# Block 1's head: compressed-bias products spread between modulation slabs, distance-bias flips behind the gate products, and two gates in two column groups

## The chip, the core and the metric

The kernel runs on one NeuronCore of a Trainium2 chip. TensorE (PE in the profile) does matrix products into eight PSUM banks, VectorE (DVE) and ScalarE (ACT) read and write them, SyncE (SP) issues most of the transfers. Every engine runs its own instruction stream and waits on semaphores. The metric is the device time of one execution in microseconds; the median of several runs counts.

## The reference

Two transformer blocks run one after the other on 256 tokens of 1024 channels, all in float32. The change lies at the start of the first one:

```python
mod = jnp.dot(jax.nn.silu(c), w_ada[l]) + b_ada[l]          # 6 x 1024 modulation values
sh1, sc1, gt1, sh2, sc2, gt2 = jnp.split(mod, 6)
h = rmsnorm(x, g_pre_mix[l]) * (1.0 + sc1) + sh1
z = jnp.dot(h, w_in[l])                                     # 3360 columns
(q_m, k_m, v_m, o_m, i_m, f_m, q_a, kc_a, ..., g_a) = jnp.split(z, split_at)
# i_m, f_m: 4 columns each, the two gates of the mLSTM (+ b_gates)
# g_a: 24 columns, branch gates of the sparse attention
y_m = mlstm(...)                       # gates i_m, f_m
y_a = nsa(..., rel_bias)               # distance bias by T5 bucket, for 8 heads
```

The attention adds a bias by query-key distance in two places: to the scores of 256 x 256 keys (from `rel_bias`, one 256-wide row set for each of 8 heads), and to the scores against 15 compressed keys. Behind the attention come a mixture of 32 experts and the second block; they aren't changed.

## The kernel before, in words

Each engine has a function for block 1 that writes out its order by hand. Block 1's weights come as slabs of 1 MB (1024 x 256) into eight slots of a ring. SP issues them in the order of `EARLY`: eight slabs of w_ada (j = 0 to 7), then w_in slabs with pairs of w_ada between. SP waits for `early_used` of the slab eight places earlier before it refills a slot.

**Modulation.** `modulation(p)` on PE multiplies silu(c) with slabs 2p and 2p + 1 of w_ada. It works in four column groups of 32 columns: eight contraction chunks go to groups 0 to 3 in turn (L949), into bank 6 or 7. DVE copies the bank (`modulation_rows`, L634), and `modulation_columns(p)` (L958) sums the groups and turns 4 x 128 values into columns of bank 4. Modulation 0 to 3, that is 2048 values, is what h needs. When the last column product is done, `ada_made` is raised. DVE then makes the modulation, A1, and h in eight chunks, each of which raises `h_ready` (L659 to L662).

**Compressed bias.** For each of 2 query tiles and 15 compressed keys, PE multiplies a 33 x 128 slice of a one-hot table with `rel_bias` (33 x 8) (L993): 30 small products, and 60 instructions, since a float32 product takes two. They go into bank 0, all between `modulation(1)` and `modulation_columns(0)`; DVE copies the bank to `CB` (L653) behind its work on sq.

**Distance bias.** A row of bias by distance goes to DRAM and comes back skewed into `GB` (8 heads x 256), raising `bias_read`. PE turns it over with eight products against a flip matrix (L1006, 16 instructions) into banks 0 to 3, raising `bias_turned`; ACT copies the four banks to `BQ` (L491) and raises `bias_ready`. PE waits for this before the gates, since the gate products reuse bank 0.

**Gates.** `columns` (L1020) makes i_m and f_m: 4 weight columns x 256 tokens each, eight chunks, one gate behind the other, in partitions 0 to 3 of bank 0 (the second gate in the second half of the bank). This is unit 0. Unit 1 is the branch gates (L1026, `rows`: 128 tokens are the stationary side and 24 columns move). Units 2 and on are the w_in slabs, each into bank u % 4 (L1020).

A unit u >= 4 waits until ACT has emptied the bank of unit u - 4 (`z_out`).

The functions that the diff touches:

## Time and profile before

| | us |
|---|---|
| median of 3 runs | 2113.45 |
| lowest, highest | 2105.99, 2114.02 |
| profiled execution | 2115.26 |
| its span | 2113.4 |
| PE busy in the span | 1992.0 (94%) |
| DVE, ACT busy | 479.7, 327.1 |
| mean PEclk, share of 2.4 GHz | 0.963 |

The span is the time from the first to the last instruction of the profiled execution; its own time is 1.9 us longer. Busy PE is no PE at its peak: PEclk, the clock that was granted, is given for each stretch (1.00 is 2.4 GHz and 0.50 is 1.2 GHz). In a timeline each line is a run of like instructions: start, length, engine, line of the kernel, what it writes and reads, the tile (contraction rows * columns), the moving data, and how many. A bracket says how long the engine was idle before and what released it. All times are from the start of the span.

### The profile page before, as it was taken

What the parts mean: (1) busy time and instruction counts of PE and PEld (TensorE: products, weight loads), DVE (VectorE), ACT (ScalarE), POOL (GpSimd) and SP (SyncE); (2) the same over time, 40 slices, a digit from 0 to 9 for tenths busy, and PEclk for the clock granted to TensorE, in tenths of its full rate; (3) what the DMA queues carried; (4) which work ended last, traced back from release to release, by engine and by line L of the source; (5) the groups of instructions that cost most, each with busy time, mean ns of one, the idle gap of its engine ahead of it and who ended that gap; (6) DMA issues with size and microseconds to landing.
All of it is one profiled execution on the core that took longest, in us unless ns stands there. A gap on an engine that the chain in (4) does not pass through costs nothing.

```text
span 2113.4 us, 25809 instructions
## 1 busy us (share of the span) xinstructions
PE 1992.0 (94%) x10136; PEld 1206.3 (57%) x10137; DVE 479.7 (23%) x1240; ACT 327.1 (15%) x699; POOL 10.9 (1%) x26
## 2 busy tenths in 40 slices
PE   7999678999999999999999999898999999899999
PEld 5787464333332333333233333776888888688887
DVE  2212632111111111111111111554211015531100
ACT  1111411111111111111111111243000003410000
POOL 0000000000000000000000000000000000000000
PEclk8998696999999999999999999998999999999999
DMA  9877022999999899999998999922343562334330
GB/s 309 254 231 278 0 88 71 418 418 419 417 417 418 330 417 419 418 417 417 419 418 333 419 417 411 318 86 80 119 141 88 150 199 80 120 120 153 100 107 20
DMA packets 245454, 552.35 MB, mean 261 GB/s; under 512 B 16505, under 2 KB 178659, under 8 KB 212499
## 3 DMA queue, kind: packets, MB, share of 16 engines
q1 hardware_dynamic: 236336, 547.96, 68.9%
q10 hardware_dynamic: 8674, 2.82, 0.6%
q0 software_dynamic: 384, 0.72, 0.2%
q8 instruction: 44, 0.72, 0.1%
q14 instruction: 16, 0.12, 0.0%
HBM read 550.41 MB, written 1.06 MB: 261 GB/s over the span
## 4 chain that ended last, share of the span: by engine, by line
PE 65%; DMA 11%; SPq 8%; DVE 3%; issue 1%; ACT 1%; ACTq 0%
PE bank L1598 16%; PE bank L1344 12%; DMA ring<-in_w_up_dram 11%; SPq L1292 7%; PE bank L1366 7%; PE bank L1828 7%; PE bank L1603 4%; PE bank L1323 2%; PE bank L1305 2%; PE bank L1719 2%; PE bank L1715 2%; PE bank L1613 2%; PE bank L1210 1%; PE bank L1336 1%; DVE act_t_e L1449 1%
## 5 line engine op out<-in xcount | busy, mean ns | idle before, releaser
L1344 PE MATMUL bank<-ring,x_expert 128*64 128x512 f32 x2176 | 489.6, 598 | 32.0 <-DMA ring<-in_w_up_dram 32.0
L1344 PEld LDWEIGHTS bank<-ring,x_expert 128*64 128x64 f32 x2176 | 147.4, 137 | 372.7 <-issue 277.4
L1598 PE MATMUL bank<-yT,ring 128*128 128x272 f32 (+1 forms) x1408 | 313.9, 386 | 0.0
L1598 PEld LDWEIGHTS bank<-yT,ring 128*128 128x128 f32 x1408 | 267.5, 190 | 45.8
L1366 PE MATMUL bank<-ring,act_t_e 128*64 128x512 f32 x1088 | 241.0, 595 | 6.9 <-DVE act_t_e L1449 6.9
L1366 PEld LDWEIGHTS bank<-ring,act_t_e 128*64 128x64 f32 x1088 | 77.6, 137 | 148.3 <-issue 148.3
L1828 PE MATMUL bank<-ffn_act,ring 128*128 128x272 f32 (+1 forms) x704 | 158.1, 386 | 0.0
L1828 PEld LDWEIGHTS bank<-ffn_act,ring 128*128 128x128 f32 x704 | 133.7, 190 | 22.8
L1441 DVE TENSOR_SCALAR glu<-bank 128x512 f32<-128x512 f32 x34 | 23.5, 692 | 440.5 <-PE bank L1344 440.5
L1396 ACT ACTIVATE sig<-glu 128x512 f32<-128x512 f32 x34 | 21.4, 630 | 536.2 <-DVE lin L1442 536.2
L1603 PE MATMUL bank<-ring,hT 128*128 128x256 f32 x384 | 85.5, 381 | 0.0
L1603 PEld LDWEIGHTS bank<-ring,hT 128*128 128x128 f32 x384 | 72.2, 190 | 11.5 <-issue 2.0
L2244 DVE TENSOR_TENSOR probs<-bank,probs 128x272 f32<-128x272 f32 (+1 forms) x40 | 15.5, 428 | 251.4 <-ACT probs L2015 251.4
L1020 PE MATMUL bank<-hT,ring 128*128 128x256 f32 x320 | 70.6, 381 | 0.0
L1323 PE MATMUL bank<-pg_t,y_expert 64*128 64x256 f32 x560 | 69.9, 389 | 0.7 <-ACT y_expert L1403 0.7
L1323 PEld LDWEIGHTS bank<-pg_t,y_expert 64*128 64x128 f32 x560 | 51.2, 186 | 33.8 <-issue 27.6
L1421 DVE COPY hot<-cst 64x64 f32 x35 | 6.5, 187 | 275.6 <-PE bank L1336 275.1
L1305 PE MATMUL bank<-h_rows_sb,psel 128*64 128x512 f32 x280 | 67.8, 606 | 0.0
L1020 PEld LDWEIGHTS bank<-hT,ring 128*128 128x128 f32 x320 | 60.3, 190 | 10.0 <-issue 2.1
L1403 ACT ACTIVATE y_expert<-bank 128x512 f32<-128x512 f32 x34 | 20.3, 597 | 225.9 <-PE bank L1366 225.9
L2015 ACT ACTIVATE probs<-bank 128x272 f32<-128x272 f32 (+1 forms) x40 | 13.4, 388 | 269.6 <-PE bank L1598 269.6
L1396 ACT ACT_TABLE_LOAD x34 | 43.6, 1283 | 0.6
(464 smaller groups left out, 1687.9 us busy)
## 6 DMA issues: line engine op xcount, KB each, us to landing
ring<-in_w_up_dram SPq DMA_DIRECT2D x256, 1024.0 KB, 19.0
ring<-in_w_down_dram SPq DMA_DIRECT2D x128, 1024.0 KB, 22.0
ring<-in_w_gu_dram SPq DMA_DIRECT2D x44, 1024.0 KB, 5.4
ring<-in_w_in_dram SPq DMA_DIRECT2D x33, 1024.0 KB, 8.9
ring<-in_w_ada_dram SPq DMA_DIRECT2D x24, 1024.0 KB, 10.2
ring<-in_w_down_dram SPq DMA_DIRECT2D x32, 704.0 KB, 6.4
ring<-in_w_out_dram SPq DMA_DIRECT2D x12, 1024.0 KB, 8.2
cst<-in_consts_dram SPq DMA_DIRECT2D x1, 1361.5 KB, 10.1
```

What stands on the lines that cost most here:

```text
L1020: ins = mm(dst, w(k), hv[:, k, :], start=(k == 0), stop=(k == CHUNKS - 1))
L1292: sp.dma_start(dst, src).then_inc(slot_in[j], 16)
L1305: ins = mm(bankG[CAP * half:CAP * half + CAP, :], psel[:, t, :], h2[:, t, 512 * half:512 * half + 512], start=(t == 0), stop=(t == 1))
L1323: ins = mm(bank[:, S * (k % 2):S * (k % 2) + S], ye[r, P * k:P * k + P], pgt[r, :], start=False, stop=False, skip_group_check=True)
L1344: ins = mm(bank[CAP * half:CAP * half + CAP, :], xe[:, k, :], ring[:, k, a:a + 512], start=False, stop=(k == CHUNKS - 1))
L1366: ins = mm(bankY[CAP * half:CAP * half + CAP, :], rows_, w[:, 512 * half:512 * half + 512], start=(k == 0), stop=(k == CHUNKS - 1))
L1396: act.activation(sg[:], gl[:], ACT.Sigmoid, scale=ALPHA).then_inc(q["sig_ready"], 1)
L1598: ins = mm(bank[:, 0:columns], w[:, k, P * m:P * m + P], src[:, k, 0:columns], start=(k == 0), stop=(k == CHUNKS - 1))
L1603: ins = mm(pb[bank][:, a:a + 256], hT[:, k, P * t:P * t + P], w[:, k, :], start=(k == 0), stop=(k == CHUNKS - 1))
L1613: ins = mm(pb[c][:, 0:T2], w_x[c // 2][:, k, P * (c % 2):P * (c % 2) + P], yT[:, k, :], start=(k == 0), stop=(k == CHUNKS - 1))
L1715: mm(pb[OUT2_BANKS[m]][:, 0:n], w[:, k, P * (m % 2):P * (m % 2) + P], yT[:, k, 0:n], start=(k == 4), stop=False)
L1828: ins = mm(pb[DOWN_BANKS[l][m]][:, 0:n], w[:, k, :], FA[:, kk, 0:n], start=(kk == 0), stop=(kk == NF - 1))
```

## The change

1. The 30 compressed-bias products go into bank 3 in place of bank 0, and are split: 7 behind `modulation(1)`, 4 between the two slabs of `modulation(2)`, 3 behind `modulation_columns(1)`, 4 between the two slabs of `modulation(3)`, and 12 behind `ada_made`.
2. The gates i_m and f_m are made together, chunk by chunk, one in partitions 0 to 3 and one in partitions 32 to 35 of bank 0, in two column groups. PE waits for each h chunk before the pair.
3. The flips of the distance bias go behind the gates, into banks 1, 2, 5 and 6. PE waits for ACT's copies (`bias_ready`) at unit 1. ACT copies them behind the gate rows.
4. DVE copies the compressed bias behind h; PE waits for that copy at unit 3.

```diff
--- before.py
+++ after.py
@@ -382,6 +382,7 @@
         score_bank = lambda pair, side: pb[(0, 6)[pair % 2] + side]
         heads_of = lambda pair: (2 * (pair // 2), 2 * (pair // 2) + 1)
         MOD_AT = 400
+        BIAS_BANKS = (1, 2, 5, 6)
 
         def mod_bank(p):
 
@@ -486,11 +487,6 @@
             act.dma_start(GB[:], skewed).then_inc(s["bias_read"], 16)
             for dst, src in ((WCK, w_cmp_k), (WCV, w_cmp_v)):
                 act.dma_start(dst, src[0].rearrange("(m odd) d e -> (odd d) m e", odd=2)).then_inc(s["cmp_w_in"], 16)
-            act.wait_ge(s["bias_turned"], 1)
-            for b in range(4):
-                ins = act.activation(BQ[:, 2 * b:2 * b + 2, :], pb[b][:].rearrange("p (h n) -> p h n", h=2), ACT.Copy)
-            ins.then_inc(s["bias_ready"], 1)
-
 
             def z_wait(u):
                 act.wait_ge(s["z_made"], u + 1)
@@ -501,7 +497,11 @@
             act.wait_ge(s["small_in"], 16 * N_SMALL)
             z_wait(0)
             act.activation(GR[:, 0, :], pb[0][0:MH, 0:S], ACT.Identity, bias=BG[:, 0:1])
-            act.activation(GR[:, 1, :], pb[0][0:MH, S:2 * S], ACT.Identity, bias=BG[:, 1:2]).then_inc(s["z_out"], 1)
+            act.activation(GR[:, 1, :], pb[0][32:32 + MH, 0:S], ACT.Identity, bias=BG[:, 1:2]).then_inc(s["z_out"], 1)
+            act.wait_ge(s["bias_turned"], 1)
+            for b in range(4):
+                ins = act.activation(BQ[:, 2 * b:2 * b + 2, :], pb[BIAS_BANKS[b]][:].rearrange("p (h n) -> p h n", h=2), ACT.Copy)
+            ins.then_inc(s["bias_ready"], 1)
             z_wait(1)
             act.activation(GA[:], pb[1][:, 0:48].rearrange("p (t n) -> p t n", t=2), ACT.Sigmoid).then_inc(s["z_out"], 1)
 
@@ -649,8 +649,6 @@
 
             dve.wait_ge(s["rstd_ready"], 1)
             st(tt(sqv, xv, spread(rstd[:, 0:S], CHUNKS), ALU.mult))
-            dve.wait_ge(s["cmp_bias_made"], 1)
-            dve.tensor_copy(CB[:], pb[0][:, 0:240]).then_inc(s["cmp_bias_ready"], 1)
             modulation_rows(2)
             modulation_rows(3)
             dve.wait_ge(s["params_ready"], 1)
@@ -660,6 +658,8 @@
             st(stt(A1[:], mod[:, 8:16], 1.0, pc("g_pre_mix", CHUNKS), ALU.add, ALU.mult))
             for k in range(CHUNKS):
                 ts(hv[:, k, :], sqv[:, k, :], A1[:, k:k + 1], mod[:, k:k + 1], ALU.mult, ALU.add).then_inc(s["h_ready"], 1)
+            dve.wait_ge(s["cmp_bias_made"], 1)
+            dve.tensor_copy(CB[:], pb[3][:, 0:240]).then_inc(s["cmp_bias_ready"], 1)
 
 
             def conv(j):
@@ -934,7 +934,7 @@
                 pe.wait_ge(slot_in[n % EARLY_SLOTS], 16 * (n // EARLY_SLOTS + 1))
                 return slab(n % EARLY_SLOTS, CHUNKS, 256)
 
-            def modulation(p):
+            def modulation(p, between=None):
 
 
                 if p >= 4:
@@ -943,6 +943,8 @@
                     pe.wait_ge(s["rows_copied"], p - 1)
                 bank = pb[mod_bank(p)]
                 for j in (2 * p, 2 * p + 1):
+                    if between and j % 2:
+                        between()
                     w = arrive(EARLY_AT["ada", j])
                     for k in range(CHUNKS):
                         g = 32 * (k % 4)
@@ -984,30 +986,34 @@
             pe.wait_ge(s["var_ready"], 1)
             nb = BUCKETS + 1
             mm(pb[5][0:AH, 0:384], rbx[:], C["rev"][0:nb, :], start=True, stop=True).then_inc(s["trel_made"], 1)
+            by_par = rbx[:].rearrange("b (hh par) -> b par hh", par=2)
+            tiles = [(q, i) for q in range(TT) for i in range(NCMP)]
+
+            def bias_tiles(first, last):
+                for q, i in tiles[first:last]:
+                    a = P * q - CMP_STRIDE * i + 224
+                    dst = pb[3][:, 0:240].rearrange("p (par q hh i) -> p par q hh i", par=2, q=2, hh=4)[:, :, q, :, i]
+                    ins = mm(dst, C["fwd"][0:nb, a:a + P], by_par, start=True, stop=True)
+                return ins
+
             modulation(1)
-            by_par = rbx[:].rearrange("b (hh par) -> b par hh", par=2)
-            for t in range(TT):
-                for i in range(NCMP):
-                    a = P * t - CMP_STRIDE * i + 224
-                    dst = pb[0][:, 0:240].rearrange("p (par q hh i) -> p par q hh i", par=2, q=2, hh=4)[:, :, t, :, i]
-                    ins = mm(dst, C["fwd"][0:nb, a:a + P], by_par, start=True, stop=True)
-            ins.then_inc(s["cmp_bias_made"], 1)
+            bias_tiles(0, 7)
             pe.wait_ge(s["params_ready"], 1)
             modulation_columns(0)
-            modulation(2)
+            modulation(2, lambda: bias_tiles(7, 11))
             modulation_columns(1)
-            modulation(3)
+            bias_tiles(11, 14)
+            modulation(3, lambda: bias_tiles(14, 18))
             modulation_columns(2)
             modulation_columns(3).then_inc(s["ada_made"], 1)
-
-            pe.wait_ge(s["cmp_bias_ready"], 1)
-            pe.wait_ge(s["bias_read"], 16)
-            for h in range(AH):
-                ins = mm(pb[h // 2][:, S * (h % 2):S * (h % 2) + S], C["flip"], GB[:, h, :], start=True, stop=True)
-            ins.then_inc(s["bias_turned"], 1)
+            bias_tiles(18, len(tiles)).then_inc(s["cmp_bias_made"], 1)
 
 
             def unit(u):
+                if u == 1:
+                    pe.wait_ge(s["bias_ready"], 1)
+                if u == 3:
+                    pe.wait_ge(s["cmp_bias_ready"], 1)
                 if u >= 4:
                     pe.wait_ge(s["z_out"], u - 3)
                 return pb[u % 4]
@@ -1026,10 +1032,17 @@
                     ins = mm(dst, hv[:, k, P * t:P * t + P], w(k), start=(k == 0), stop=(k == CHUNKS - 1))
                 return ins
 
-            pe.wait_ge(s["bias_ready"], 1)
             pe.wait_ge(s["small_in"], 16 * N_SMALL)
-            columns(unit(0)[0:MH, 0:S], lambda k: wg[:, k, 0:4], first=True)
-            columns(pb[0][0:MH, S:2 * S], lambda k: wg[:, k, 4:8]).then_inc(s["z_made"], 1)
+            for k in range(CHUNKS):
+                pe.wait_ge(s["h_ready"], k + 1)
+                for gate in range(2):
+                    ins = mm(pb[0][32 * gate:32 * gate + MH, 0:S], wg[:, k, MH * gate:MH * gate + MH], hv[:, k, :], start=(k == 0), stop=(k == CHUNKS - 1),
+                             skip_group_check=True)
+            ins.then_inc(s["z_made"], 1)
+            pe.wait_ge(s["bias_read"], 16)
+            for h in range(AH):
+                ins = mm(pb[BIAS_BANKS[h // 2]][:, S * (h % 2):S * (h % 2) + S], C["flip"], GB[:, h, :], start=True, stop=True)
+            ins.then_inc(s["bias_turned"], 1)
             for t in range(TT):
                 ins = rows(unit(1)[:, 24 * t:24 * t + 24], lambda k: wga[:, k, :], t)
             ins.then_inc(s["z_made"], 1)
```

## Rows read from the trace of the kernel before

**Rows 1.** The page: span, and the chain that ended last by engine.
```profile
span 2113.4 us, 25809 instructions
...
PE 65%; DMA 11%; SPq 8%; DVE 3%; issue 1%; ACT 1%; ACTq 0%
```

**Rows 2.** The page, costliest groups: products in two column halves, 512 columns moving.
```profile
L1344 PE MATMUL bank<-ring,x_expert 128*64 128x512 f32 x2176 | 489.6, 598 | 32.0 <-DMA ring<-in_w_up_dram 32.0
```

**Rows 3.** Timeline of PE, 25 to 67 us: start, length, instructions, idle before.
```profile
27.17 1.07 PE L949 MATMUL bank<-ring,silu_c 128*32 128x256 f32 x16 [0.52 <-DMA ring<-in_w_ada_dram]
28.17 10.65 PE L993 MATMUL bank<-rel_bias_sb,cst 33*128 33x8 f32 x60
38.75 1.86 PE L958 MATMUL bank<-share,ring 128*128 128x1 f32 x8
40.54 3.64 PE L949 MATMUL bank<-ring,silu_c 128*32 128x256 f32 x32
...
45.22 1.93 PE L949 MATMUL bank<-ring,silu_c 128*32 128x256 f32 x32
47.08 1.95 PE L958 MATMUL bank<-share,ring 128*128 128x1 f32 x16
48.89 3.70 PE L1006 MATMUL bank<-conv_out,cst 128*128 128x256 f32 x16
54.74 8.69 PE L1020 MATMUL bank<-hT,w_gate_rows 128*4 128x256 f32 x32 [2.15 <-ACT bias_tiles L491]
63.36 3.75 PE L1026 MATMUL bank<-w_branch_gates,hT 128*128 128x24 f32 x32
66.96 14.06 PE L1020 MATMUL bank<-hT,ring 128*128 128x256 f32 x64
```

**Rows 4.** Windows of the head: busy us and counts by engine, PEclk, DMA.
```profile
28.20:31.00 2.80, 2.80 (x29) 2.80 (x25) 2.69 (x2) 0.00 (x0) 0.00 (x0) 0.96 1.07 351
34.00:38.80 4.80, 4.80 (x24) 4.78 (x24) 0.00 (x0) 0.00 (x0) 0.00 (x0) 0.50 1.10 348
40.50:44.10 3.60, 3.60 (x33) 1.41 (x33) 0.00 (x0) 0.00 (x0) 0.00 (x0) 0.50 1.14 318
54.70:58.00 3.30, 3.26 (x8) 1.01 (x9) 0.00 (x0) 0.00 (x0) 0.00 (x0) 0.50 1.12 322
58.00:63.40 5.40, 5.40 (x26) 2.04 (x24) 0.00 (x0) 0.00 (x0) 0.00 (x0) 0.99 1.10 344
```

**Rows 5.** Timelines of DVE and ACT, 49 to 55 us.
```profile
49.16 0.17 DVE L659 TENSOR_TENSOR modulation<-bank,param_cols 128x16 f32<-128x16 f32 x1 [1.25 <-PE bank L958]
...
49.58 2.68 DVE L662 TENSOR_SCALAR hT<-sq,A,modulation 128x256 f32<-128x256 f32 x8
...
52.63 2.06 ACT L491 ACTIVATE bias_tiles<-bank 128x512 f32<-128x512 f32 x4 [26.46 <-PE bank L1006]
```

**Rows 6.** SP's queue: issue of modulation slabs 4 and 7, start and length.
```profile
17.87 3.35 SPq L423 DMA_DIRECT2D ring<-in_w_ada_dram  x1
...
27.20 4.40 SPq L423 DMA_DIRECT2D ring<-in_w_ada_dram  x1
```

**Rows 7.** The same issues: size, and us from issue to landing (slab 4, slab 7).
```profile
ring<-in_w_ada_dram SPq DMA_DIRECT2D x1, 1024.0 KB, 13.7
...
ring<-in_w_ada_dram SPq DMA_DIRECT2D x1, 1024.0 KB, 16.9
```

**Rows 8.** Timeline of PE, 142 to 168 us, first pieces and the products behind them.
```profile
142.78 0.31 PE L1070 MATMUL bank<-ring 128*64 128x30 f32 x2
143.02 0.31 PE L1072 MATMUL bank<-ring 128*15 128x64 f32 x4
...
151.93 16.59 PE L1026 MATMUL bank<-ring,hT 128*128 128x256 f32 x64
```

**Rows 9.** Windows, 152 to 160 us.
```profile
152.00:157.00 5.00, 5.00 (x13) 4.03 (x13) 0.00 (x0) 0.81 (x4) 0.00 (x0) 0.50 0.01 4
157.00:160.00 3.00, 3.00 (x15) 2.64 (x15) 0.00 (x0) 0.00 (x0) 0.00 (x0) 0.99 0.00 0
```

## The prediction

> **What bounds the kernel now.** I read the page first: one core, 2113.4 us of span, and a chain that is TensorE (PE) for 65%, with DMA for 11% [rows 1]. The change touches the first 70 us, so I then read PE's timeline there [rows 3], the windows for the clock [rows 4], and the issues and landings of the modulation slabs [rows 6, 7]. From 28 to 67 us PE has one idle piece, 2.15 us before the gate products; from 66.96 us, the first w_in unit, it goes straight on. So the quantity to forecast is when that unit starts. SP refills a slot only when PE has used it, so a shift of that start moves what is behind it, the expert stream included.
>
> Two things in the head aren't plain from busy time. First the clock: PEclk is 0.96 over 28.2 to 31.0 and then 0.50, that is 1.2 in place of 2.4 GHz [rows 4]. PE had ended slab products at 28.17 and did nothing but bias products after. It came back between 44.1 and 45.2, at the end of a piece of unbroken slab products: 32 of these take 3.64 us at the low level, 1.93 at the high one [rows 3]. It was low again over 54.7 to 58.0, behind the flips and the 2.15 us wait. Second, the slabs. Slab 4 is issued at 17.87 and lands 13.7 us later, at 31.6; slab 7 is issued at 27.20 and lands 16.9 later, at 44.1 [rows 6, 7]; 5 and 6 lie between. Slab 7's 16 products begin at about 45.22 + 1.93/2 = 46.2 [rows 3]. PE is thus only 2.1 us behind the DMA there: however fast the work before it becomes, no more than 2.1 us can be won at that point.
>
> **The bias products.** They are 60 instructions (30 tiles, two passes each), 10.65 us [rows 3]. In the window from 34.0 to 38.8, 24 of them take 4.80 us, 0.20 each at the low clock [rows 4]. From 31.0 to the end at 38.8 that makes 39, so the first 21 took 2.85 us, 0.135 each, at the high one. All are still made; only their place changes.
> The first 14 run at the high clock: 1.9 us, to 30.1. The 8 instructions of column products follow, to about 31.1. I take the clock to fall at about 31 as now, since PE does small products throughout, as now. From there all is at the low level: slab products 3.64/32 = 0.114 us, column products 1.86/8 = 0.232, bias products 0.20 each [rows 3]. Slab 4 (landed 31.6) takes 1.8 us, to 33.4; 8 bias instructions, to 35.0; slab 5, to 36.85; columns(1) 1.86, to 38.7; 6 bias, to 39.9; slab 6, to 41.7; 8 bias, to 43.3; then PE waits for slab 7 until 44.1. So these 36 instructions cost nothing: the transfer of slabs 4 to 7 covers them, with 0.8 us to spare; were the slabs there, all 7.5 us would be on the path. Slab 7's products end at 45.95 and two column groups, 3.7 us, at 49.65 (DVE's copy of the rows runs beside the first). That is ada_made, now at 47.08 + 1.95 = 49.03. So +0.6 us: 2.1 won at the slab, 0.9 lost on its products and 1.8 on the columns, to the clock.
> The remaining 24 stand behind ada_made: 4.8 us low, 3.2 high. DVE makes h there: 0.13 us to its start, 0.42 for two small operations, 2.68 for eight chunks [rows 5]. The first chunk would be there at 50.5 and the last at 52.9; PE reaches the gates at 54.45. So 0.9 us of the 24 is covered by the first chunk and 4 us lie bare, though these products also take the time in which the flips hide now.
>
> Between slab products and bias products PE changes the shape of its tiles, four times more than now. No row isolates such a change. Below it is bounded by nothing. Above: the compression products change shape with every piece, and a piece of two takes 0.24 us with its work (142.78 to 143.02) [rows 8], so four changes stay under 1 us. I take nothing, as the nearest row has two products in that time, and most changes fall where PE has a slab to wait for. The Trainium skill (TensorEngine Tiling (Array Packing), Key Properties) says that changing the tiling mode drains TensorE. By that rule the sum would be larger by up to that 1 us, if a drain fills a whole such piece; no row shows a drain by itself.
>
> **The gates.** 32 instructions of 256 moving columns: 8 starts in 3.3 us low, 0.41 each, and 26 in 5.4 us high, 0.21 [rows 4]; from 54.74 to 63.36 they take 8.62 us. In two column groups two can run at once. The nearest row is L1344, whose products alternate two column halves: 489.6/2176 = 0.225 us for each of 512 columns [rows 2], while on a full tile 14.06/64 = 0.220 us go by for each of 256 [rows 3]. That is nearly two at a time. So 0.206 low and 0.112 high; bounded by 3.6 us (all high, full overlap) and 8.6 (no overlap). I take the overlap, L1344 being the same pattern. The new waits for each chunk cost nothing, h being complete. From 54.45 to about 58.05 at the low level (it held 3.3 us into the gates), 17 instructions go; 15 at 0.112 end at 59.7. Won: 8.6 - 5.25 = 3.4 us.
>
> **The flips.** 16 instructions, 3.70 us [rows 3]. Now they run while DVE makes h; in the new order they stand bare behind the gates, to 63.4. ACT adds the gate biases beside them and then copies four banks, 2.06 us [rows 5], before bias_ready, for which PE waits at unit(1). So the stall isn't removed: it is the same 2.15 us, in front of the branch-gate rows. Those start at 65.55; the first w_in unit follows as far behind as now (66.96 - 63.36 = 3.6), at 69.15. Queued behind ACT's copies are only the sigmoid's table load and the branch gates, for which nobody waits soon. DVE's copy of the compressed bias comes behind h, and only unit 3, 7 us later, waits for it. SP's and ACT's DMA issues keep their order; with slabs 4 and 5 used earlier and 7 about as now, no issue is later.
>
> **The sum** at the first w_in unit: -0.3 (gates start at 54.45, not 54.74, the +0.6 and the bias products in it), -3.4 (gates), +3.7 (flips bare), +2.15 (wait) = +2.2 us. The profiled execution took 2115.3 us, so 2117.5 on its footing; it lay 1.8 above the median of the three runs, 2113.45, so I say 2115.7. About 0.5%, 10.6 us, is what a measurement of this kernel can tell from no change; this is far inside.
>
> **Rivals.**
> (1) *The clock stays or comes back before slab 7 lands*: faster. For it: 3.6 us of unbroken slab products brought it back. Against: here no piece of them is longer than 1.8 us, and later the low level lasted through full products, begun at 151.93, until about 157 [rows 8, 9]. Then slab 7's products take 0.97 us and the columns 1.95: ada_made at 47.0; 24 bias at 0.135, gates from 50.2; 3.6 to 5.2 us of gates, and 3.7 + 2.15 + 3.6: the unit starts at 63.3 to 64.9, -3.7 to -2.1 us, 2110 to 2111. PEclk when slab 7 lands decides.
> (2) *A second fall behind the moved wait*: slower. 2.15 us idle and then rows with 24 moving columns, nothing large between; after the idle piece of today the level is low for 3.3 us. Against: the rows at 63.36 run high throughout. It costs 1.7 us if 3.4 us go at half speed, 3.4 if 6.8 do: +4 to +5.6, 2117 to 2119. The clock at the first w_in unit decides.
> (3) *The gate groups don't overlap*: 32 at 0.41 and 0.21 again, +3.4: +5.6, 2119. L1344 speaks against it.
> (4) *Measurably slower*: as (2), but low for 17 us on end, through the rows and a w_in unit, for a loss of 8.4 us: 2124 and more. After 151.93 it held for 5 us of large products only.
> (5) *Measurably faster*: rival 1 without any wait at unit(1) makes 6 us; more would have to come from the difference among runs, 8 us in the three shown.
>
> **How the numbers follow.** Forecast 0.47, rival 1 0.20, rival 2 0.22, rival 3 0.04, rival 4 0.04, rival 5 0.03. The cases from 1 to 3 lie at -3.7 to +5.6 us, 2110 to 2119; the runs lie from 2105.99 to 2114.02, so a median of few moves by some 3 us more either way: 2107 to 2122, which leaves out rivals 4 and 5 and a tail. Within 0.5%: forecast and rivals 1 to 3, 0.93; slower 0.04 (4), faster 0.03 (5).
>
> **What would show it.** Right: PEclk 0.50 from about 31 to the gates; a wait of about 1 us for slab 7; ada_made near 49.7, 24 bias instructions in 4.8 us behind it; gates in about 5.2 us, flips directly behind; 2.15 us idle on ACT in front of the branch-gate rows; the first w_in unit near 69.2. Wrong: PEclk 1.00 at 44, gates of 8 us, slab 7 landing elsewhere than at 44, no wait at unit(1). The time would be wrong above all if what follows doesn't shift as a block: the clock falling at other places in the 200 to 360 us stretch, where ACT and DVE lead, or another pace of the expert stream.

## The result and the profile after

The changed kernel took 2116.28 us (median of 20 runs, 2113.00 to 2120.61), the kernel before 2112.53 (20 runs beside them, 2105.99 to 2116.12). The ratio is 1.0022, with a 95% interval of 1.0015 to 1.003: a small loss, clear of no change: 4.7 us by the ratio and 3.8 by the medians. It is inside the 0.5% that the prediction took as the least that a measurement can tell. The profiled execution of the changed kernel took 2119.35 us, 3.1 above its median, with a span of 2117.5; that of the kernel before took 2115.26, 2.7 above its own.

PE's timeline of the changed kernel (start, length, engine, line, operation, tile, moving data, count). L951 are slab products, L996 compressed-bias products, L960 column products, L1039 the two gates, L1044 the flips, L1032 the branch-gate rows, L1026 the w_in units.

```profile
28.48 1.73 PE L996 MATMUL bank<-rel_bias_sb,cst 33*128 33x8 f32 x14
...
32.83 1.87 PE L996 MATMUL bank<-rel_bias_sb,cst 33*128 33x8 f32 x8
...
41.53 1.87 PE L996 MATMUL bank<-rel_bias_sb,cst 33*128 33x8 f32 x8
43.33 1.93 PE L951 MATMUL bank<-ring,silu_c 128*32 128x256 f32 x16
45.20 3.58 PE L960 MATMUL bank<-share,ring 128*128 128x1 f32 x16
48.70 5.28 PE L996 MATMUL bank<-rel_bias_sb,cst 33*128 33x8 f32 x24
53.91 6.00 PE L1039 MATMUL bank<-hT,w_gate_rows 128*4 128x256 f32 x32
59.84 3.72 PE L1044 MATMUL bank<-conv_out,cst 128*128 128x256 f32 x16
65.72 7.02 PE L1032 MATMUL bank<-w_branch_gates,hT 128*128 128x24 f32 x32 [2.15 <-ACT bias_tiles L503]
72.56 15.67 PE L1026 MATMUL bank<-hT,ring 128*128 128x256 f32 x64
88.16 1.93 PE L951 MATMUL bank<-ring,silu_c 128*32 128x256 f32 x32
```

Against [rows 3], four things are to be seen. From 28.48 to the flips PE has no idle piece: slab 7 is begun at 43.33, just when it lands (issue and landing below: 27.49 + 15.8 = 43.3). That is 14.9 us behind the end of modulation(1), where it was 18.0 (46.2 - 28.17). Between the slabs stand small products. The 2.15 us of idle time is still there, but in front of the branch-gate rows. And these rows take 7.02 us where they took 3.75, and the first two w_in units (64 instructions) 15.67 where they took 14.06.

SP's issue of slab 7, and its way to landing:

```profile
27.49 3.58 SPq L424 DMA_DIRECT2D ring<-in_w_ada_dram  x1
```

```profile
ring<-in_w_ada_dram SPq DMA_DIRECT2D x1, 1024.0 KB, 15.8
```

ACT's gate rows and its four copies of the flipped bias, the work that the wait is for:

```profile
60.02 0.46 ACT L499 ACTIVATE gate_rows<-bank,gate_bias 4x256 f32<-4x256 f32 x1 [33.23 <-PE bank L1039]
...
63.60 2.06 ACT L503 ACTIVATE bias_tiles<-bank 128x512 f32<-128x512 f32 x4 [2.63 <-PE bank L1044]
```

The windows of the changed kernel (busy us and counts of PE, PEld, DVE, ACT, POOL, then PEclk, DMA share, GB/s), beside [rows 4]:

```profile
28.00:31.00 3.00, 3.00 (x34) 2.57 (x26) 2.38 (x2) 0.00 (x0) 0.00 (x0) 1.00 1.09 352
55.00:58.00 3.00, 3.00 (x16) 0.94 (x14) 0.00 (x0) 0.00 (x0) 0.00 (x0) 0.50 1.13 310
61.00:64.00 3.00, 2.56 (x12) 1.90 (x11) 0.00 (x0) 0.40 (x1) 0.00 (x0) 1.00 1.11 349
68.00:71.00 3.00, 3.00 (x16) 3.00 (x15) 0.00 (x0) 0.00 (x0) 0.00 (x0) 0.50 0.48 161
71.00:75.00 4.00, 4.00 (x15) 3.55 (x15) 0.00 (x0) 0.21 (x1) 0.00 (x0) 0.50 0.00 2
```

PEclk is at 0.50 from 31.5 us on and is still there at 58, where before it was back at 45. It is 1.00 over 61 to 64, and down again over 68 to 75; windows of 1 us put this second low stretch at 65.6 to 75.8. It is new: before, the rows from 63.36 on ran at the high level.

To compare executions that don't start the head at the same time I count from the end of modulation(1), which is the start of the bias products: 28.17 before, 28.48 after. The first w_in unit starts 38.8 us behind it before and 44.1 after, +5.3. At the next piece of modulation (80.95 and 88.16) it is +6.9. Later some of that comes back. These are the large products behind the compression (in [rows 8] for the kernel before), the gates' row spreading and the first mLSTM product, of the changed kernel:

```profile
158.99 15.14 PE L1032 MATMUL bank<-ring,hT 128*128 128x256 f32 x64
...
200.76 5.83 PE L1114 MATMUL bank<-max_rows,cst 4*128 4x512 f32 x8
206.52 1.22 PE L1124 MATMUL bank<-conv_out 128*128 128x256 f32 x2
```

and the same of the kernel before:

```profile
195.25 7.17 PE L1101 MATMUL bank<-max_rows,cst 4*128 4x512 f32 x8
202.35 1.22 PE L1111 MATMUL bank<-conv_out 128*128 128x256 f32 x2
```

and a window at the start of each spreading, first before, then after:

```profile
195.00:197.00 2.00, 1.99 (x4) 1.04 (x5) 0.85 (x6) 0.00 (x0) 0.00 (x0) 0.50 1.02 430
```

```profile
200.00:202.00 2.00, 1.39 (x5) 0.79 (x6) 1.48 (x9) 0.00 (x0) 0.00 (x0) 1.00 1.00 418
```

From the same origin the product starts 178.0 us behind, not 174.2: +3.9. So 3.0 us are given back between 88 and 206 us. Two pieces of like work hold 2.8 of them: the products behind the compression (15.14 us, before 16.59) and the spreading (5.83, before 7.17), which began at the high clock after and at the low one before. Counted from the origin the spans end 3.8 us apart, so behind 206 us the shift is carried to the end as a block.

### The profile page after: what moved, and what is told of

It is laid out like the page before. It is cut to its first block, busy times and chain, and to the rows that moved or that the text cites. A ratio compares the mean times of both kernels' runs of the same rounds, so it can differ in the third digit from the quotient of the medians.

```text
span 2117.5 us, 25809 instructions
## 1 busy us (share of the span) xinstructions
PE 1995.3 (94%) x10136; PEld 1210.2 (57%) x10137; DVE 479.4 (23%) x1240; ACT 327.0 (15%) x699; POOL 10.9 (1%) x26
## 4 chain that ended last, share of the span: by engine, by line
PE 65%; DMA 11%; SPq 8%; DVE 3%; issue 1%; ACT 1%; ACTq 0%
PE bank L1611 16%; PE bank L1357 12%; DMA ring<-in_w_up_dram 11%; SPq L1305 8%; PE bank L1841 7%; PE bank L1379 7%; PE bank L1616 4%; PE bank L1336 2%; PE bank L1318 2%; PE bank L1732 2%; PE bank L1728 2%; PE bank L1626 1%; PE bank L1223 1%; PE bank L1349 1%; DVE act_t_e L1462 1%
## 5 line engine op out<-in xcount | busy, mean ns | idle before, releaser
L1026 PE MATMUL bank<-hT,ring 128*128 128x256 f32 x320 | 72.3, 387 | 0.0
L1336 PEld LDWEIGHTS bank<-pg_t,y_expert 64*128 64x128 f32 x560 | 51.2, 186 | 33.8 <-issue 27.6
L1026 PEld LDWEIGHTS bank<-hT,ring 128*128 128x128 f32 x320 | 61.5, 194 | 10.5 <-issue 2.1
## 6 DMA issues: line engine op xcount, KB each, us to landing
ring<-in_w_up_dram SPq DMA_DIRECT2D x256, 1024.0 KB, 19.2
```

The costliest lines, as they stand in the source:

```text
L1026: ins = mm(dst, w(k), hv[:, k, :], start=(k == 0), stop=(k == CHUNKS - 1))
L1336: ins = mm(bank[:, S * (k % 2):S * (k % 2) + S], ye[r, P * k:P * k + P], pgt[r, :], start=False, stop=False, skip_group_check=True)
```

## The experiments

Ratios are to the kernel before, run on the same chip beside each. "First unit" is the start of the first w_in unit behind the end of modulation(1), in the one profiled execution, whose time is the last column.

| | ratio, 95% interval | median us | first unit, us | profiled, us |
|---|---|---|---|---|
| before | 1 | 2112.5 to 2114.0 | 38.8 | 2115.26 |
| the change | 1.0022 [1.0015, 1.003] | 2116.3 | 44.1 | 2119.35 |
| e1 gates alone | 0.9985 [0.9973, 0.9996] | 2110.1 | 33.8 | 2110.70 |
| e2 spread alone | 1.0031 [1.0018, 1.0044] | 2119.3 | 43.3 | 2114.22 |
| e3 flips alone | 1.0022 [1.0012, 1.0033] | 2117.0 | 41.7 | 2116.87 |
| e4 change, wait at unit 2 | 0.9996 [0.9984, 1.0008] | 2111.5 | 37.2 | 2110.94 |
| e5 change, wait filled | 1.0015 [1.0004, 1.0025] | 2117.1 | 41.8 | 2116.83 |
| e6 early flips, no wait, two groups | 0.9961 [0.9947, 0.9975] | 2105.9 | 33.1 | 2105.91 |
| e7 as e6, bias spread | 0.9999 [0.9989, 1.0009] | 2111.9 | 40.6 | 2118.15 |
| e8 as e4, slab pairs unbroken | 0.9979 [0.9965, 0.9993] | 2108.7 | 33.9 | 2110.82 |
| e9 as e8, early flips, tail between | 0.9982 [0.9969, 0.9995] | 2107.7 | 36.2 | 2106.09 |
| e10 as e9, tail behind unit 2 | 0.9988 [0.9976, 1.0000] | 2109.6 | 34.7 | 2108.62 |
| e11 is e6 again | 0.9962 [0.9948, 0.9975] | 2104.7 | 31.5 | 2108.03 |

The median is over 7 (e6) to 12 executions of each, 20 of the change. The first unit is to be read with care, for one piece of the head differs from profile to profile although its code is the same: the 60 bias products in one piece, from their start to the column products, take 10.6 us before, 8.9 in e1, 9.0 in e3, 9.6 in e6 and 11.0 in e11. The clock falls 2.6 us into them before, 4.5 in e1, 3.6 in e6 and 2.1 in e11, by windows of 1 us. Only a difference well above 2 us at the first unit says something by itself; pieces behind ada_made can be compared one by one.

**e1: the gates alone.** The kernel before, with the gates' products changed; ACT reads the second gate from partitions 32 to 35.

```diff
-            columns(unit(0)[0:MH, 0:S], lambda k: wg[:, k, 0:4], first=True)
-            columns(pb[0][0:MH, S:2 * S], lambda k: wg[:, k, 4:8]).then_inc(s["z_made"], 1)
+            for k in range(CHUNKS):
+                pe.wait_ge(s["h_ready"], k + 1)
+                for gate in range(2):
+                    ins = mm(pb[0][32 * gate:32 * gate + MH, 0:S], wg[:, k, MH * gate:MH * gate + MH], hv[:, k, :], start=(k == 0), stop=(k == CHUNKS - 1),
+                             skip_group_check=True)
+            ins.then_inc(s["z_made"], 1)
```

> The kernel before with one edit: i_m and f_m made together in two column groups; flips, waits and bias products stay. Theory (two groups overlap nearly 2 to 1): the gates take about 5.1 us in place of 8.6, some half of them at the low clock as now, and the first w_in unit starts about 3.5 us earlier, for about 3.5 us less in all. Rival (groups don't overlap): gates 8.6 us, no change.

PE's timeline of e1:

```profile
53.51 5.29 PE L1034 MATMUL bank<-hT,w_gate_rows 128*4 128x256 f32 x32 [2.15 <-ACT bias_tiles L491]
58.73 3.75 PE L1026 MATMUL bank<-w_branch_gates,hT 128*128 128x24 f32 x32
62.32 14.06 PE L1020 MATMUL bank<-hT,ring 128*128 128x256 f32 x64
```

The gates take 5.2 us until the rows start, where they took 8.6, and the whole kernel 0.15% less (3.1 us by the medians, 3.5 expected). The first unit is 5.0 us sooner; 1.7 of these are the bias products, not the gates. The groups overlap. In e6, with the clock high throughout, all 32 instructions take 3.55 us (54.02 to 57.57), 0.111 each; one behind the other they take 0.21 at that level [rows 4]. That is 1.9 to 1. This part of the change is the gain that it set out to be.

**e2: the spread alone.** The changed kernel, with flips, wait and gates as before. Shown is PE's side; ACT's work goes back with it.

```diff
-                if u == 1:
-                    pe.wait_ge(s["bias_ready"], 1)
...
             pe.wait_ge(s["small_in"], 16 * N_SMALL)
-            for k in range(CHUNKS):
-                pe.wait_ge(s["h_ready"], k + 1)
-                for gate in range(2):
...
-            ins.then_inc(s["z_made"], 1)
             pe.wait_ge(s["bias_read"], 16)
             for h in range(AH):
                 ins = mm(pb[BIAS_BANKS[h // 2]][:, S * (h % 2):S * (h % 2) + S], C["flip"], GB[:, h, :], start=True, stop=True)
             ins.then_inc(s["bias_turned"], 1)
+            pe.wait_ge(s["bias_ready"], 1)
+            columns(unit(0)[0:MH, 0:S], lambda k: wg[:, k, 0:4], first=True)
+            columns(pb[0][0:MH, S:2 * S], lambda k: wg[:, k, 4:8]).then_inc(s["z_made"], 1)
```

> The changed kernel with only the bias products spread (bank 3, CB copied behind h, waited for at unit 3); flips in front of the gates with the wait in front of them, gates one behind the other. Theory: the clock is at the low level from about 31 us on and stays there through the 24 bias products behind ada_made, flips 5 to 7 us, then the 2.15 us wait and gates of 8 us or more: the first w_in unit 6 to 8 us later than before. Rival (spreading is harmless, only the moved wait costs): within 1 us of before.

PE's timeline of e2:

```profile
48.51 5.29 PE L997 MATMUL bank<-rel_bias_sb,cst 33*128 33x8 f32 x24
53.73 5.35 PE L1037 MATMUL bank<-conv_out,cst 128*128 128x256 f32 x16
```

The spread by itself costs 0.31%, more than the whole change. The 24 bias instructions behind ada_made take 5.2 us, in which before the flips ran. The flips behind them take 5.35 us in place of 3.70, for PE comes to them at the low clock. In the head, what should have been free is on the path twice: by its own time, and by what it does to the products behind it. But this profile doesn't show the 0.31%: its execution is one of the faster five of twelve (2113.06 to 2115.74 us; the other seven took 2118.91 to 2122.51), and though its first unit is 4.5 us late, it ends 1.4 us sooner than the profile before, counted from the end of modulation(1). What the slower seven did differently wasn't profiled.

**e3: the flips alone.** The kernel before, with the flips (into banks 1, 2, 5, 6) and their wait moved (the wait for the compressed bias stays in front of the gates, which reuse bank 0). Shown is PE's side; ACT's copies move behind its gate rows.

```diff
             pe.wait_ge(s["cmp_bias_ready"], 1)
-            pe.wait_ge(s["bias_read"], 16)
-            for h in range(AH):
-                ins = mm(pb[h // 2][:, S * (h % 2):S * (h % 2) + S], C["flip"], GB[:, h, :], start=True, stop=True)
-            ins.then_inc(s["bias_turned"], 1)
...
+                if u == 1:
+                    pe.wait_ge(s["bias_ready"], 1)
...
-            pe.wait_ge(s["bias_ready"], 1)
             pe.wait_ge(s["small_in"], 16 * N_SMALL)
             columns(unit(0)[0:MH, 0:S], lambda k: wg[:, k, 0:4], first=True)
             columns(pb[0][0:MH, S:2 * S], lambda k: wg[:, k, 4:8]).then_inc(s["z_made"], 1)
+            pe.wait_ge(s["bias_read"], 16)
+            for h in range(AH):
+                ins = mm(pb[BIAS_BANKS[h // 2]][:, S * (h % 2):S * (h % 2) + S], C["flip"], GB[:, h, :], start=True, stop=True)
+            ins.then_inc(s["bias_turned"], 1)
```

> The kernel before with only the flips and their wait moved: bias products in one piece, gates one behind the other and started right behind h, then the flips into banks 1, 2, 5, 6, wait at unit 1. Theory (the 2.15 us idle between flips and the branch-gate rows makes the clock fall again): gates 6.9 us from about 50.3, rows at the low clock, the first w_in unit about 4 us later than before, or 0 to 1 us later if the fall comes but is short. Rival (no fall): the first w_in unit 0.4 us earlier than before, no change in time.

PE's timeline of e3:

```profile
48.46 8.75 PE L1019 MATMUL bank<-hT,w_gate_rows 128*4 128x256 f32 x32 [1.11 <-DVE hT L663]
...
63.02 6.95 PE L1025 MATMUL bank<-w_branch_gates,hT 128*128 128x24 f32 x32 [2.15 <-ACT bias_tiles L504]
69.79 15.82 PE L1019 MATMUL bank<-hT,ring 128*128 128x256 f32 x64
```

The second fall is there without any spread: rows of 6.95 us behind the idle piece, and 15.82 us for the first two units. The time is 0.22% up. I had expected gates of 6.9 us; they took 8.7, since part of them ran at the low level (PEclk 0.50 over 50 to 52). PE now waits 1.1 us for h in front of them, time that the flips used to fill; that this wait brought the fall is likely, but no run separates it.

**e4: the wait one unit later.** The changed kernel, so that the rows cover ACT's copies.

```diff
-        BIAS_BANKS = (1, 2, 5, 6)
+        BIAS_BANKS = (2, 5, 6, 7)
...
-                if u == 1:
+                if u == 2:
                     pe.wait_ge(s["bias_ready"], 1)
```

> The changed kernel with the flips in banks 2, 5, 6, 7 and the wait for ACT's copies at unit 2 in place of unit 1, so that the branch-gate rows run while ACT copies. Theory (the wait is what lets the clock fall behind 65 us): no idle, no second stretch of low clock; the first w_in unit 2.15 + 5 = about 7 us earlier than in the changed kernel, some 2 us under the kernel before. Rival (the fall comes from the rows with 24 moving columns): only 2.15 us less than the changed kernel, clock low behind 65 us.

PE's timeline of e4:

```profile
62.34 3.65 PE L1032 MATMUL bank<-w_branch_gates,hT 128*128 128x24 f32 x32
65.83 14.06 PE L1026 MATMUL bank<-hT,ring 128*128 128x256 f32 x64
```

No idle time, rows of 3.65 us, units of 14.06: no second fall. The first unit comes 6.9 us sooner than in the changed kernel and the ratio goes from 1.0022 to 0.9996, some 5 us for one wait moved by one unit. But a gain on the kernel before, which I had expected (2 us), isn't shown; the interval holds 1.

**e5: the wait filled.** Is it the idle time, or the rows? The changed kernel, with five more flips into bank 7, which nobody reads; they are additional work without use.

```diff
             ins.then_inc(s["bias_turned"], 1)
+            for i in range(5):
+                mm(pb[7][:, 0:S], C["flip"], GB[:, i, :], start=True, stop=True)
```

> The changed kernel with five more flip products (10 instructions of 256 columns, about 2.2 us) into bank 7, which nobody reads, in the 2.15 us in which PE waits at unit 1. PE's order and the wait stay; only the idle time is filled. Theory (it is the idle stretch in front of the branch-gate rows that lets the clock fall): the rows and the first units stay at 2.4 GHz, the first w_in unit comes 3.3 us earlier than in the changed kernel and the end some 5 us earlier. Rival (the rows themselves bring it down): rows still 7 us, no gain.

PE's timeline of e5:

```profile
64.10 2.32 PE L1047 MATMUL bank<-conv_out,cst 128*128 128x256 f32 x10
66.41 3.77 PE L1032 MATMUL bank<-w_branch_gates,hT 128*128 128x24 f32 x32
70.01 15.74 PE L1026 MATMUL bank<-hT,ring 128*128 128x256 f32 x64
```

Half a hit. The rows run in 3.77 us, so the idle time in front of them was what made them take 7.02. But the first units still take 15.74: PEclk is 1.00 over the rows and 0.50 over 70 to 73, behind them. The first unit comes 2.2 us sooner than in the changed kernel (3.3 expected), and the ratio, 1.0015, isn't clear of the changed kernel's. So here the clock fell without idle time, behind the rows, whose products have 24 moving columns. The same rows kept the high clock before and in e1, e2, e4, e6 and e8 to e11; what makes the difference isn't shown.

**e6: the order turned round.** The kernel before, its bias products in one piece, with the flips where they were but in banks that nobody needs soon, and the gates in two column groups as in e1 (not shown again).

```diff
+        BIAS_BANKS = (2, 5, 6, 7)
...
-            pe.wait_ge(s["cmp_bias_ready"], 1)
             pe.wait_ge(s["bias_read"], 16)
             for h in range(AH):
-                ins = mm(pb[h // 2][:, S * (h % 2):S * (h % 2) + S], C["flip"], GB[:, h, :], start=True, stop=True)
+                ins = mm(pb[BIAS_BANKS[h // 2]][:, S * (h % 2):S * (h % 2) + S], C["flip"], GB[:, h, :], start=True, stop=True)
...
+                if u == 2:
+                    pe.wait_ge(s["bias_ready"], 1)
...
-            pe.wait_ge(s["bias_ready"], 1)
+            pe.wait_ge(s["cmp_bias_ready"], 1)
```

> The kernel before with bias products in one piece, flips in front of the gates but into banks 2, 5, 6, 7, gates in two column groups without the wait for ACT's copies, and that wait at unit 2. Theory: no idle piece, the flips keep the clock at 2.4 GHz, gates 3.6 to 3.8 us; the first w_in unit 30 us behind the end of modulation(1), where it is 33.8 with the gates alone and 38.8 before; in all about 3.7 us under the gates alone, near 2106. Rival (the clock falls between 50 and 60 us for another reason): only the 2.15 us of the wait.

PE's timeline of e6:

```profile
39.51 3.64 PE L950 MATMUL bank<-ring,silu_c 128*32 128x256 f32 x32
...
50.39 3.70 PE L1006 MATMUL bank<-conv_out,cst 128*128 128x256 f32 x16
54.02 3.62 PE L1036 MATMUL bank<-hT,w_gate_rows 128*4 128x256 f32 x32
57.57 3.75 PE L1028 MATMUL bank<-w_branch_gates,hT 128*128 128x24 f32 x32
61.17 14.06 PE L1022 MATMUL bank<-hT,ring 128*128 128x256 f32 x64
```

This is the fastest order measured: 2105.9 us, ratio 0.9961, and once more 0.9962 as e11 (e8's and e9's intervals still overlap it). PE has no idle piece and no fall between the flips and the compression. The sum behind ada_made is as expected (3.6 + 3.6 + 3.6 = 10.8 us from the flips to the first unit). The first unit itself is 3.1 us later than expected, since ada_made was 22.3 us behind modulation(1), not 30 - 10.8 = 19.2. In this execution the slab pair of modulation(2), at 39.51, ran unbroken for 3.6 us and left the clock low; it came back only behind the next pair, at about 48.8. So one unbroken pair doesn't always bring it back.

**e7: e6 with the bias products spread**, the last 24 instructions behind the gates. As in the changed kernel they go into bank 3, DVE copies them behind h, and PE waits for that copy at unit 3 and no longer before the gates.

```diff
-            for t in range(TT):
-                for i in range(NCMP):
...
+            modulation(1)
+            bias_tiles(0, 7)
...
-            modulation(2)
+            modulation(2, lambda: bias_tiles(7, 11))
             modulation_columns(1)
-            modulation(3)
-            modulation(3)
+            bias_tiles(11, 14)
+            modulation(3, lambda: bias_tiles(14, 18))
...
                     ins = mm(pb[0][32 * gate:32 * gate + MH, 0:S], wg[:, k, MH * gate:MH * gate + MH], hv[:, k, :], start=(k == 0), stop=(k == CHUNKS - 1),
                              skip_group_check=True)
             ins.then_inc(s["z_made"], 1)
+            bias_tiles(18, len(tiles)).then_inc(s["cmp_bias_made"], 1)
```

> The order of e6 (flips behind ada_made, two gate groups, wait at unit 2), but with the bias products spread as in the changed kernel and the last 24 instructions behind the gates. Theory (spread, they hold the clock at 1.2 GHz until large products run on end): flips 5 us or more, the first w_in unit about 36 us behind the end of modulation(1), 5 to 6 us behind e6. Rival (spreading costs nothing where nothing waits): within 1 us of e6.

PE's timeline of e7:

```profile
48.69 6.45 PE L1037 MATMUL bank<-conv_out,cst 128*128 128x256 f32 x16
55.06 3.62 PE L1043 MATMUL bank<-hT,w_gate_rows 128*4 128x256 f32 x32
58.62 3.06 PE L997 MATMUL bank<-rel_bias_sb,cst 33*128 33x8 f32 x24
61.61 7.02 PE L1032 MATMUL bank<-w_branch_gates,hT 128*128 128x24 f32 x32
68.45 15.47 PE L1026 MATMUL bank<-hT,ring 128*128 128x256 f32 x64
```

and the window of 1 us in which the clock falls:

```profile
61.00:62.00 1.00, 1.00 (x7) 0.97 (x7) 0.29 (x1) 0.04 (x1) 0.00 (x0) 0.54 1.10 348
```

Between e6 and e7 lies 0.38%, 8 us (6.0 by the medians; the intervals are apart), for the same products at other places. PE waits for none of them; DVE alone does, for its copy. Up to ada_made e7 is 1.5 us ahead (20.8 against 22.3). The flips pay 2.7 us more (6.37 for 3.63 to the start of the gates), the tail 3.0 us, the rows 3.2 (6.84 for 3.60), the units 1.4. The second fall came with no idle time at all: at about 61.1, 2.5 us into the 24 bias instructions and ahead of the rows. So small products on end can be enough for it. They aren't always: in e9 and e10 the same 24 instructions leave the clock high. And e7's profile is of the slowest of its twelve executions (2118.15 us; six of them took 2108.86 to 2110.77), so how many of the others had this fall isn't known.

**e8: slab pairs unbroken.** e4, its bias products outside the pairs.

```diff
-            bias_tiles(0, 7)
+            bias_tiles(0, 11)
...
-            modulation(2, lambda: bias_tiles(7, 11))
+            modulation(2)
             modulation_columns(1)
-            bias_tiles(11, 14)
-            modulation(3, lambda: bias_tiles(14, 18))
+            bias_tiles(11, 18)
+            modulation(3)
```

> The kernel with the wait at unit 2 (e4) with its bias products only outside the slab pairs: 11 tiles behind modulation(1), 7 between columns(1) and modulation(3), 12 behind ada_made. Theory (3.6 us of slab products on end bring the clock back, as in the kernel before): high clock behind modulation(2) or behind modulation(3), ada_made 1 to 2 us earlier than in e4. Rival (the small products keep it low wherever they stand): ada_made as in e4, 19.5 us behind the end of modulation(1).

PE's timeline and windows of e8:

```profile
40.77 3.31 PE L951 MATMUL bank<-ring,silu_c 128*32 128x256 f32 x32
44.01 1.95 PE L960 MATMUL bank<-share,ring 128*128 128x1 f32 x16
45.88 4.33 PE L996 MATMUL bank<-rel_bias_sb,cst 33*128 33x8 f32 x24
```

```profile
44.00:47.00 3.00, 3.00 (x30) 2.98 (x26) 1.53 (x5) 0.00 (x0) 0.00 (x0) 0.99 1.14 315
47.00:50.00 3.00, 3.00 (x16) 3.00 (x15) 2.18 (x7) 0.00 (x0) 0.00 (x0) 0.50 1.10 311
```

The clock comes back within modulation(3): 32 slab products in 3.24 us, columns(2) and (3) in 1.87 where e4 takes 3.50. It doesn't within modulation(2), whose pair was broken by a wait of 0.76 us for a slab. ada_made is 17.2 us behind modulation(1), in e4 19.5. It is down again 1.1 us into the bias tail (0.50 over 47 to 50). Its ratio is 0.9979 to e4's 0.9996; their intervals overlap, so the whole kernel's gain is likely, the head's is seen.

**e9 and e10: both together.** e8's front, flips directly behind ada_made (ACT's copies ahead of its gate rows), wait at unit 2; the last 24 bias instructions between flips and gates (e9, whose edit to e8 on PE stands here) or behind `column_unit(2, 0)` (e10).

```diff
             modulation_columns(3).then_inc(s["ada_made"], 1)
-            bias_tiles(18, len(tiles)).then_inc(s["cmp_bias_made"], 1)
...
+            pe.wait_ge(s["bias_read"], 16)
+            for h in range(AH):
+                ins = mm(pb[BIAS_BANKS[h // 2]][:, S * (h % 2):S * (h % 2) + S], C["flip"], GB[:, h, :], start=True, stop=True)
+            ins.then_inc(s["bias_turned"], 1)
+            bias_tiles(18, len(tiles)).then_inc(s["cmp_bias_made"], 1)
             pe.wait_ge(s["small_in"], 16 * N_SMALL)
...
-            pe.wait_ge(s["bias_read"], 16)
-            for h in range(AH):
-                ins = mm(pb[BIAS_BANKS[h // 2]][:, S * (h % 2):S * (h % 2) + S], C["flip"], GB[:, h, :], start=True, stop=True)
-            ins.then_inc(s["bias_turned"], 1)
```

> Unbroken slab pairs as in e8, then flips directly behind ada_made, the last 24 bias instructions between flips and gates, gates in two groups, wait at unit 2. Theory (large products on both sides keep the clock up): the first w_in unit 17.2 + 3.7 + 3.1 + 3.6 + 3.6 = 31 us behind the end of modulation(1), 2 us under e6 (33.1), near 2104. Rival (24 small instructions between are enough for a fall): gates or rows at 1.2 GHz, 2 to 5 us more, no better than e6.

> As e9, but the last 24 bias instructions behind unit 2, the first w_in unit; unit 3 then waits some 0.5 us for their copy. Theory: the first w_in unit 28 us behind the end of modulation(1), the bias products and the wait 3.7 us after it, in sum as e9 within 1 us. Rival (small products and the wait bring the clock down for one stretch): 2 to 3 us more than e9.

PE's timeline of e9:

```profile
41.13 1.93 PE L952 MATMUL bank<-ring,silu_c 128*32 128x256 f32 x16
43.66 1.93 PE L952 MATMUL bank<-ring,silu_c 128*32 128x256 f32 x16 [0.60 <-DMA ring<-in_w_ada_dram]
45.52 3.57 PE L961 MATMUL bank<-share,ring 128*128 128x1 f32 x16
48.95 5.43 PE L1037 MATMUL bank<-conv_out,cst 128*128 128x256 f32 x16
```

Both missed by 5 us or more at the first unit (36.2 and 34.7). The likely reason is in the second line: slab 7 wasn't there yet and PE waited 0.60 us for it (0.81 in e10), so the pair was broken after all, and the clock stayed low through columns and into the flips (5.43 us, in e10 6.49). It is argued, not shown, since in e6 an unbroken pair left the clock low too. If it holds, what e8 gained hangs on when one slab lands. Behind the flips both kept the high clock in spite of the tail, e10 in spite of another 0.59 us of idle time behind it. At the next piece of modulation e10 is 2.1 us behind e9 (52.3 and 50.2 us from the origin); 1.1 of these are its longer flips.

> The kernel of e6 once more, beside e9 and e10 on one chip: about 0.4% faster than the kernel before, as it was. Theory: the low clock ends ahead of the flips and doesn't come back before the compression. Rival (e6 was a favourable stretch of runs): within 0.2% of before.

e11 confirms e6: two chips, the same ratio. Here the clock was back at the end of modulation(2), and the first unit is 31.5 us behind modulation(1), 1.6 sooner than in e6. The whole execution took 2.1 us more all the same.

## Why the prediction was right, and where it was wrong

The time was: 2115.7 forecast, 2116.28 measured, range and class held. The mechanism was so only in part: what happened in the profiled execution is rival 2, to which I gave 0.22, and it cost 4.8 us where rival 2 went up to 3.4. That the time came out so near is partly luck: the first w_in unit was 3.1 us later than forecast and the first units another 1.6, of which 3.0 came back for a reason that the forecast didn't have, and the kernel before has a median of 2112.53 over 20 runs, 0.9 below the 2113.45 that the forecast counted from. The forecast's own term, +2.2 us, stands against 3.8 to 4.7 measured.

By the steps, counted from the end of modulation(1):

- *Clock low from 31 us to the gates*: right. As for the reason, e8 fits it: with unbroken pairs the clock came back in modulation(3), in e4 with broken ones it didn't. One unbroken pair isn't a sure return (e6).
- *Slab 7 as a floor, the 36 bias instructions free under it*: right to 0.8 us. It landed at 43.3, not 44.1, and PE arrived with it, without the wait of 0.8 us. It was begun 3.2 us sooner than before, counted from modulation(1), though I had called 2.1 the most that could be won: the landing moved too. The low clock took back 1.0 on its products and 1.7 on the columns. ada_made (the start of what follows it) came 20.2 us behind modulation(1), 20.7 before. So -0.5, not +0.6.
- *24 bias instructions*: 4.8 forecast, 5.2 measured. The 0.20 us each was too low, taken from 24 starts in a window; pieces of 8 and of 24 instructions give 0.213 each and 0.1 for the piece. At the high clock 14 took 1.66 us, 0.119 each, where I had 0.135. PE reaches the gates at 25.4, before at 26.6: -1.1, not -0.3.
- *Gates in two groups*: 5.25 forecast, 5.9 measured, since the low level lasted longer into them; 0.111 us each at the high level against 0.112 forecast.
- *Flips bare, +3.7, and the same 2.15 us of wait moved*: 3.7 and 2.15, as said (5.9 from the start of the flips to the rows).
- *Rows "as far behind as now (3.6 us)"*: this is the step that failed. The forecast had them at the high clock, with the objection that the rows at 63.36 ran high throughout; behind the moved idle piece they didn't. They took 6.84, and the first units 1.6 more. e3 shows the fall with the moved wait alone, e4 takes the wait away and the fall with it.

-1.1 - 2.7 + 3.7 + 2.15 + 3.2 = +5.3 us at the first unit, where I had +2.2. With 1.6 more in the units and 3.0 given back until 206 us, +3.9 reach the end, and 4.7 by the ratio. *What follows shifts as a block* thus held for the expert stage but not between 88 and 206 us. 2.8 of the 3.0 lie in two pieces of like work that ran longer at the high clock; this is read from one pair of profiles and tested by no run. In the other profiles the spreading takes 7.17 us too (e1, e4, e6, e7, e8, e11) or 5.4 to 5.8 (e2, e3, e5, e9, e10), so the return isn't a property of the change.

The price of the shape changes between slabs, taken as nothing and bounded by 1 us, is about 0.1 us for each piece (below): by this estimate some 0.4 us for four.

Of the change's parts, alone: gates -0.15%, spread +0.31%, flips and their wait +0.22%. They don't add up (0.38% against 0.22% together), which they needn't if the same stretch of low clock is paid once; no run tests this sum.

## What to carry to other kernels

Small products put "in the gaps" aren't free even where nothing waits for them. Here the transfers were the bound at one point. The spread brought PE to that slab 3.2 us sooner and kept 0.5 of it at ada_made, while the clock stayed at half for all large products up to and beyond it; e7 against e6 puts its price at 0.38%. Keep light work in one piece with a long run of large products behind it. Before a wait is moved, see what is between it and the next large work: one unit later, with other PSUM banks, it was free, and ahead of light rows it cost 2.15 us of idle time and 4.8 more in clock. And where the clock falls differs between executions, so judge such a change by medians beside each other, and see where the profiled execution lies among its fellows before its head is taken for theirs.

## What the runs showed of the hardware

- PE can be busy without a gap and still lose its clock: in e7, from 48.69 us on there is no idle time, the clock falls 2.5 us into 24 instructions of 8 moving columns, and the rows behind them run at half speed (7.02 us for 3.65 in e4). The same 24 instructions behind the flips (e9) or behind a w_in unit (e10) leave it high.
- A piece of products of another tile shape costs about 0.1 us beyond its products. At the low clock a bias piece of 8 instructions holds PE 1.80 us (41.53 to 43.33 above) and one of 24 holds it 5.21 (48.70 to 53.91): 0.213 each and 0.10 for the piece. A slab piece of 16 between bias pieces takes 1.87, half of an unbroken pair at the same clock 1.79 (half of 44.11 - 40.54, [rows 3]). The Trainium skill (TensorEngine Tiling (Array Packing), Key Properties) says that changing the tiling mode drains TensorE; these 0.1 us agree with a short drain, but they don't isolate it.
- The same kernel's profiles differ by where the clock's falls and returns land: e6 and e11 are one program. The clock falls 3.6 and 2.1 us into its bias products, and the first units stand 33.1 and 31.5 us behind modulation(1). One profile of a head like this is good to 1 or 2 us, no better.
